# An encoder block on one core: the residuals of ten of eleven down projections, one VectorE operation for two token halves

## The chip, the cores and the metric

One Trainium2 chip, one of its cores. The metric is device microseconds of one execution, the median of three runs. TensorE's granted clock was 0.993 of full over the profiled execution.

## The reference

The program computes one layer of an encoder for two sequences (1024 tokens of 1024 channels each, float32), and a final norm. The layer has a mixing part (retention with decay over 8 heads, a pooling branch, gates, an output projection), which adds its result to x, and then the part around the change, a gated MLP with a short convolution over tokens (D_FF = 2816):

```python
h2 = (_rmsnorm(x, g_ffn) * (1.0 + scale2) + shift2).astype(dt)
up = jnp.einsum('bsd,df->bsf', h2, w_up)
up = _dwconv_centred(up, conv_w, conv_b)
act, lin = jnp.split(up, 2, axis=-1)
ffn = jnp.einsum('bsf,fd->bsd', jax.nn.gelu(act) * lin, w_down)
return x + gate2 * ffn
```

`gate2` is a vector of one number for each channel and sequence.

## The kernel before

The two sequences are worked off one after the other, each through the stages mix, mid (the second norm) and ffn. Channels lie on partitions and tokens along the free axis: `xT[seq]` holds x as 8 blocks (`d`) of 128 channels by 1024 tokens. Every float32 matrix is split into a high and a low part, and each product is made of three passes (high x high, low x high, high x low), so a product over two chunks of 128 takes 6 matmuls for each half (512) of the tokens.

In the ffn stage the 2816 inner channels are 22 sets of 128 for the activated and the linear side. A set is multiplied as 7 products (`product`, L708; line 867 is the down projection's matmul). VectorE adds the products up (L1895 to L1924), ScalarE applies the middle tap (L1348), VectorE the taps before and after (`side_before` L1932, `side_after` L1939), ScalarE the GELU (L1353), VectorE the product of both sides (`gated` L1946), and ScalarE and VectorE split the result into its high and low part (`a_high` L1364, `a_low` L1952).

Two sets make a **group** g (0 to 10) with a down projection of its own (in the texts below, group g stands for that projection): for each of the 8 channel blocks d and each half of the tokens one **row** of 6 matmuls into one 512-column bank of PSUM. Rows come as d = 0 half 0, d = 0 half 1, d = 1 half 0 and so on, 16 in all, and row r goes to bank 4 + r % 4. VectorE then adds gate2 times the bank to `xT` (`down_residual`, L1969). A row may start once the residual of the row four before it has freed its bank; this is told by the count of `res_done`:

```python
if r >= 4:
    pe.wait_ge(*res_done.at(where, r - 3))
```

Every engine works through its own fixed order. `FFN_ITEMS` sets it: the down projection of group g - 1 stands between set 2g and set 2g + 1, and the residual of group 9 and that of group 10 follow each other at the end. On VectorE the convolution of that set s = 2g isn't done when the down rows begin, and the loop around `down_residual` puts the rest between the residuals: for s > 2 `side_before` of the linear side after d = 0, `side_after` after d = 1, `gated` after d = 2 (for the first down, s = 2, both sides' taps after d = 0 to 3 and `gated` after d = 4; for the down projection of group 9 also `a_low` after d = 6). The last down projection (g = 10) has another order of rows, all d of one half first, and its own function, `last_residual` (L1977).

GpSimd and ScalarE prepare the weights beside this: they add pieces of them (L1689, L1692, L1696, L1699) and split them into high and low (L1293 on ScalarE, L1682 on GpSimd), as TensorE frees the slots. In the traces `f_w` is the split weights, `a_split` the split inner activations (`hc_lo` for the last group), `cv` the convolution, `u_sb` and `t_sb` the sums.

Of the kernel before, what the change touches and what calls it, by code (L numbers as in the profile page):

```python
# [22 lines left out]
ALU = mybir.AluOpType  # L23
# [6 lines left out]
HALF = 512  # L30
# [156 lines left out]
def encoder_program(nc, x, xt, vec, conv, w_ada, w_in, decay_f, decay_b, w_pool, w_out, w_up, w_down, consts, y):  # L187
    ctx = ExitStack()
    with ctx:  # L189
        def sb(name, shape, dt=F32, stack=ctx):  # L190
            return stack.enter_context(nc.sbuf_tensor(name, shape, dt))
# [4 lines left out]
        ps = ctx.enter_context(nc.psum_tensor("ps", [P, 4, 2 * HALF], F32))  # L196
# [6 lines left out]
        def at(name, kib, shape, dt=F32):  # L203
            return nc.alloc_sbuf_tensor_at(name, shape, dt, offset=FIXED + int(kib * 1024))
# [4 lines left out]
        modT = sb("modT", [P, N_SEQ, 48])  # L209
# [20 lines left out]
        xT = [at(f"xT{s}", (0, 112)[s], [P, KC, S]) for s in range(N_SEQ)]  # L230
# [58 lines left out]
        def tally(name, setup=0, **per):  # L289
            return Tally(sem(name), setup, **per)  # L290
# [64 lines left out]
        res_done = tally("residual_done", 4, mix=KC, ffn=2 * KC * GROUPS)  # L355
# [63 lines left out]
        down_done = tally("down_done", 0, ffn=2 * KC * GROUPS)  # L419
# [1344 lines left out]
        def _(dve):  # L1764
# [198 lines left out]
            def down_residual(where, g, d):  # L1963

                seq, r = where[1], g * KC + d
                for half in range(2):
                    cols = slice(half * HALF, (half + 1) * HALF)
                    dve.wait_ge(*down_done.at(where, 2 * r + half + 1))
                    dve.scalar_tensor_tensor(xT[seq][:, d, cols], ps[:, 2 + r % 2, cols], modT[:, seq, 40 + d:41 + d],  # L1969
                                             xT[seq][:, d, cols], ALU.mult, ALU.add).then_inc(res_done.sem, 1)  # L1970

            def last_residual(where, row):

# [119 lines left out]
            for d in range(2):  # L2093
                half = slice(d * DK, (d + 1) * DK)
                dve.tensor_scalar(pairT[half, :, T_DC:T_DC + 2], lg[half, d, :, :], float(P), None, ALU.mult)
            for h in range(2):
                half = slice(h * DK, (h + 1) * DK)
# [11 lines left out]
            for seq in range(N_SEQ):  # L2109
# [30 lines left out]
                for pr in range(PAIRS):  # L2140
                    where = ("mix", seq, pr)
# [234 lines left out]
                where = ("ffn", seq, 0)  # L2376
# [88 lines left out]
                for kind, n in FFN_ITEMS:  # L2465
# [12 lines left out]
                    elif n == GROUPS - 1:  # L2478
                        for row in range(2 * KC):
                            last_residual(where, row)  # L2480
                            beside_last(row)
                    else:
                        for d in range(KC):
                            down_residual(where, n, d)
                            if before[0] == "set" and s == 2:
                                if d < 4:
                                    (side_before, side_after)[d % 2](where, s, d // 2)
                                elif d == 4:
                                    gated(where, s)
                            elif before[0] == "set":  # L2490
                                if d == 0:
                                    side_before(where, s, 1)
                                elif d == 1:
                                    side_after(where, s, 1)
                                elif d == 2:
                                    gated(where, s)
                                elif d == 6 and n == GROUPS - 2:
                                    a_low(where, s)
# [37 lines left out]
```

## Time and profile before

| what | value |
|---|---|
| median of three runs | 2781.09 us (2780.56 to 2781.19) |
| profiled execution, its own time | 2779.62 us |
| its span, first to last instruction | 2777.6 us |
| TensorE matmuls busy | 2705.2 us (97%) |
| TensorE weight loads busy | 2192.7 us (79%) |
| VectorE busy | 1773.6 us (64%) |
| GpSimd busy | 1154.7 us (42%) |
| ScalarE busy | 827.4 us (30%) |
| DMA, mean | 64 GB/s |

The span is what lies between the first and the last instruction; the execution's own time is 2 us longer. A busy share is an average over stages. The names of the trace: PE is TensorE's matmuls, PEld its weight loads (which run beside them), DVE is VectorE, ACT ScalarE, POOL GpSimd. A row of a timeline gives start, duration, engine, line, operation, what is written and read, how many were merged into the row, and in brackets the idle time before it with who ended it. Ends of matmuls are modelled: each is drawn for 0.39 us and the next starts 0.23 us after it.

### The profile page before, as it was taken

How to read it: one execution, taken by the hardware profiler on the slowest of the kernel's cores; microseconds unless marked ns; L12 is line 12 of the kernel's file. 1: busy time of each engine (PE TensorE's matmuls, PEld its weight loads, DVE VectorE, ACT ScalarE, POOL GpSimd, SP SyncE). 2: the span in 40 equal slices, each digit the busy share in tenths (PEclk: the TensorE clock that was granted, in tenths of full speed). 3: DMA queues.
4: the chain of work that ended last, by engine and by line, in shares of the span. 5: the costliest groups of instructions: out<-in, count | busy, mean ns of one | idle time of the engine just before them, and what ended most of it. 6: DMA issues, size and time to landing. Idle time of an engine off the chain costs nothing. (4 is left out here: it accounts for less than half of the span.)

```text
span 2777.6 us, 31598 instructions
## 1 busy us (share of the span) xinstructions
PE 2705.2 (97%) x12548; PEld 2192.7 (79%) x12548; DVE 1773.6 (64%) x2221; ACT 827.4 (30%) x1090; POOL 1154.7 (42%) x722
## 2 busy tenths in 40 slices
PE   6999999999999999999999999999999999999997
PEld 3787888888778888888778888888877788888885
DVE  3653736545877777666788355463868766777767
ACT  4211111111543333333451111111145333333332
POOL 1122221222366666566552222212233666666664
PEclk9999999999999999999999999999999999999998
DMA  8403211120111221111421111102111112111211
GB/s 313 146 31 136 71 51 44 40 68 18 45 46 46 61 62 46 46 52 55 160 98 56 46 40 35 59 23 71 46 31 45 46 46 61 46 53 55 60 39 69
DMA packets 212482, 177.89 MB, mean 64 GB/s; under 512 B 9072, under 2 KB 182512, under 8 KB 210288
## 3 DMA queue, kind: packets, MB, share of 16 engines
q1 hardware_dynamic: 208880, 163.28, 18.6%
q10 hardware_dynamic: 3456, 12.58, 1.2%
q8 instruction: 101, 1.65, 0.2%
q14 instruction: 45, 0.37, 0.0%
HBM read 167.44 MB, written 8.39 MB: 63 GB/s over the span
## 5 line engine op out<-in xcount | busy, mean ns | idle before, releaser
L1682 POOL TENSOR_TENSOR f_w<-f_raw,f_w 128x512 fp32r<-128x512 f32 x376 | 543.7, 1459 | 524.4 <-ACT f_w L1293 523.6
L708 PE MATMUL ps<-hc_hi,f_w 128*128 128x512 f32 x2240 | 691.9, 390 | 1.6 <-DVE u_sb L1915 1.5
L1636 POOL TENSOR_TENSOR w_split<-w_raw,w_split 128x1024 fp32r<-128x1024 f32 x104 | 261.4, 2517 | 838.8 <-ACT w_split L1212 838.8
L672 PE MATMUL ps<-h_hi,w_split 128*128 128x512 f32 x1792 | 500.8, 395 | 0.0
L708 PEld LDWEIGHTS ps<-hc_hi,f_w 128*128 128x128 f32 x2240 | 418.6, 188 | 94.0 <-DVE u_sb L1915 6.4
L867 PE MATMUL ps<-a_split,f_w 128*128 128x512 f32 x1920 | 449.4, 392 | 13.0 <-DVE xT L1969 10.1
L867 PEld LDWEIGHTS ps<-a_split,f_w 128*128 128x128 f32 x1920 | 357.1, 188 | 102.3 <-DVE xT L1969 24.4
L708 PE MATMUL ps<-hc_lo,f_w 128*128 128x512 f32 x1120 | 435.9, 389 | 0.0
L672 PEld LDWEIGHTS ps<-h_hi,w_split 128*128 128x128 f32 x1792 | 332.1, 188 | 83.7 <-issue 17.2
L1293 ACT ACTIVATE f_w<-f_raw 128x512 fp32r<-128x512 f32 x376 | 226.0, 623 | 450.6 <-PE ps L867 209.9
L1076 PE MATMUL ps<-w_split,h_hi 128*128 128x512 f32 x1024 | 320.4, 394 | 10.0 <-DVE h_lo L1834 10.0
L672 PE MATMUL ps<-h_lo,w_split 128*128 128x512 f32 x896 | 276.5, 390 | 0.0
L1969 DVE SCALAR_TENSOR_TENSOR xT<-ps,modT,xT 128x512 f32<-128x512 f32 x320 | 228.0, 744 | 59.0 <-PE ps L867 58.9
L708 PEld LDWEIGHTS ps<-hc_lo,f_w 128*128 128x128 f32 x1120 | 210.2, 188 | 44.0
L1076 PEld LDWEIGHTS ps<-w_split,h_hi 128*128 128x128 f32 x1024 | 192.2, 189 | 55.9 <-issue 16.0
L1932 DVE SCALAR_TENSOR_TENSOR cv<-u_sb,convT,cv 128x1023 f32<-128x1023 f32 x80 | 148.1, 1852 | 85.8 <-ACT cv L1348 85.1
L1076 PE MATMUL ps<-w_split,h_lo 128*128 128x512 f32 x512 | 200.3, 391 | 0.0
L672 PEld LDWEIGHTS ps<-h_lo,w_split 128*128 128x128 f32 x896 | 168.2, 188 | 35.8
L1212 ACT ACTIVATE w_split<-w_raw 128x1024 fp32r<-128x1024 f32 x104 | 109.0, 1054 | 255.2 <-PE ps L1076 136.6
L2176 DVE TENSOR_TENSOR bufA<-ps,cst 128x512 f32<-128x512 f32 x32 | 22.1, 692 | 214.5 <-PE ps L1076 212.3
L1939 DVE SCALAR_TENSOR_TENSOR cv<-u_sb,convT,cv 128x1023 f32<-128x1023 f32 x80 | 157.4, 1967 | 2.1
L1222 ACT ACTIVATE bufB<-ps 128x1024 f32<-128x1024 f32 x32 | 32.8, 1024 | 373.4 <-PE ps L672 373.4
(206 smaller groups left out, 3315.4 us busy)
## 6 DMA issues: line engine op xcount, KB each, us to landing
f_raw<-in_w_up SPq DMA_DIRECT2D x168, 256.0 KB, 3.2
w_raw<-in_w_in SPq DMA_DIRECT2D x56, 512.0 KB, 3.8
f_raw<-in_w_down SPq DMA_DIRECT2D x88, 256.0 KB, 3.2
ada_late<-in_w_ada SPq DMA_DIRECT2D x16, 1024.0 KB, 5.4
xin<-in_x ACTq DMA_DIRECT2D x16, 512.0 KB, 8.7
ada<-in_w_ada SPq DMA_DIRECT2D x16, 512.0 KB, 11.2
w_raw<-in_w_in SPq DMA_DIRECT2D x64, 128.0 KB, 2.8
w_raw<-in_w_in SPq DMA_DIRECT2D x32, 256.0 KB, 3.3
```

Source lines behind the costliest of these rows:

```text
L672: ins = pe.matmul(ps[:, slot, b * HALF:(b + 1) * HALF], w[:, w_slot, col:col + P], a[:, k, b * HALF:(b + 1) * HALF], start=first and n == ...
L708: ins = pe.matmul(ps_row[:, half_of(PRODUCT_BANK[i])], a[:, cols], b, start=k == 0 and n == 0, stop=k == KQ - 1 and n == 2)
L867: ins = pe.matmul(ps_row[:, half_of(bank)], a[:, d * P:(d + 1) * P], b[:, half_of(half)], start=j == 0 and n == 0, stop=j == 1 and n == 2)
L1076: ins = pe.matmul(ps[:, slot, (t % 2) * HALF:(t % 2 + 1) * HALF], a[:, k, t * P:(t + 1) * P], w[:, ws, col:col + HALF], start=k == 0 and n ...
L1212: act.activation(w_hi[:, BLOCKS[where[0]][i][1], :], w_raw[:, i % 2, :], ACT.Copy).then_inc(hi_done.sem, 1)
L1222: act.activation(dst[:, :], ps[:, slot, :], ACT.Tanh, scale=0.5).then_inc(t.sem, 1)
L1293: act.activation(piece_slot(q)[:, 0, :], piece_raw(q), ACT.Copy).then_inc(piece_hi.sem, 1)
L1636: pool.tensor_tensor(w_lo[:, ws, :], w_raw[:, i % 2, :], w_hi[:, ws, :].bitcast(F32), ALU.subtract).then_inc(lo_done.sem, 1)
L1682: pool.tensor_tensor(piece_slot(q)[:, 1, :], piece_raw(q), piece_slot(q)[:, 0, :].bitcast(F32), ALU.subtract).then_inc(piece_lo.sem, 1)
L1932: dve.scalar_tensor_tensor(dst[:, 1:S], u[:, 0:S - 1], col[:, 0:1], dst[:, 1:S], ALU.mult, ALU.add).then_inc(side_tap[l].sem, 1)
L1939: dve.scalar_tensor_tensor(dst[:, 0:S - 1], u[:, 1:S], col[:, 2:3], dst[:, 0:S - 1], ALU.mult, ALU.add).then_inc(side_tap[l].sem, 1)
L1969: dve.scalar_tensor_tensor(xT[seq][:, d, cols], ps[:, 2 + r % 2, cols], modT[:, seq, 40 + d:41 + d], xT[seq][:, d, cols], ALU.mult, ALU.ad ...
```

## The change

`down_residual` does both token halves of a channel block in one operation of 1024 columns over two banks instead of one operation of 512 for each. It waits until both rows are done, and counts two on `res_done` when it ends. The last down projection is left as it is.

```diff
             def down_residual(where, g, d):
 
                 seq, r = where[1], g * KC + d
-                for half in range(2):
-                    cols = slice(half * HALF, (half + 1) * HALF)
-                    dve.wait_ge(*down_done.at(where, 2 * r + half + 1))
-                    dve.scalar_tensor_tensor(xT[seq][:, d, cols], ps[:, 2 + r % 2, cols], modT[:, seq, 40 + d:41 + d],
-                                             xT[seq][:, d, cols], ALU.mult, ALU.add).then_inc(res_done.sem, 1)
+                dve.wait_ge(*down_done.at(where, 2 * r + 2))
+                dve.scalar_tensor_tensor(xT[seq][:, d, :], ps[:, 2 + r % 2, :], modT[:, seq, 40 + d:41 + d],
+                                         xT[seq][:, d, :], ALU.mult, ALU.add).then_inc(res_done.sem, 2)
```

The first place is VectorE at the down projection of a group from 1 to 8; the rows name line, operation, what is written and read, and the semaphores waited for. Before:

```order
L1923 TENSOR_TENSOR u_sb<-u_sb,ps 128x512 [waits product6_done]
L1969 SCALAR_TENSOR_TENSOR xT_49<-ps,modT,xT_49 128x512 [waits down_done] x2
L1932 SCALAR_TENSOR_TENSOR cv<-u_sb,convT,cv 128x1023 [waits middle_tap_lin]
L1969 SCALAR_TENSOR_TENSOR xT_49<-ps,modT,xT_49 128x512 [waits down_done] x2
L1939 SCALAR_TENSOR_TENSOR cv<-u_sb,convT,cv 128x1023 [waits side_taps_lin]
L1969 SCALAR_TENSOR_TENSOR xT_49<-ps,modT,xT_49 128x512 [waits down_done] x2
L1946 TENSOR_TENSOR cv<-cv 128x1024 [waits gelu_done,side_taps_lin]
L1969 SCALAR_TENSOR_TENSOR xT_49<-ps,modT,xT_49 128x512 [waits down_done] x10
```

The same place with the change:

```order
L1923 TENSOR_TENSOR u_sb<-u_sb,ps 128x512 [waits product6_done]
L1967 SCALAR_TENSOR_TENSOR xT_49<-ps,modT,xT_49 128x1024 [waits down_done]
L1932 SCALAR_TENSOR_TENSOR cv<-u_sb,convT,cv 128x1023 [waits middle_tap_lin]
L1967 SCALAR_TENSOR_TENSOR xT_49<-ps,modT,xT_49 128x1024 [waits down_done]
L1939 SCALAR_TENSOR_TENSOR cv<-u_sb,convT,cv 128x1023 [waits side_taps_lin]
L1967 SCALAR_TENSOR_TENSOR xT_49<-ps,modT,xT_49 128x1024 [waits down_done]
L1946 TENSOR_TENSOR cv<-cv 128x1024 [waits gelu_done,side_taps_lin]
L1967 SCALAR_TENSOR_TENSOR xT_49<-ps,modT,xT_49 128x1024 [waits down_done] x5
```

Each pair of 512 columns has become one operation of 1024; nothing changed its place. The second place is VectorE at the end of group 9, where `a_low` of the last set stands among the residuals. With the change:

```order
L1946 TENSOR_TENSOR cv<-cv 128x1024 [waits gelu_done,side_taps_lin]
L1967 SCALAR_TENSOR_TENSOR xT_49<-ps,modT,xT_49 128x1024 [waits down_done] x4
L1952 TENSOR_TENSOR hc_lo_96<-cv,hc_lo_96 128x1024 [waits a_hi_done]
L1967 SCALAR_TENSOR_TENSOR xT_49<-ps,modT,xT_49 128x1024 [waits down_done]
L1975 SCALAR_TENSOR_TENSOR xT_49<-ps,modT,xT_49 128x512 [waits down_done] x4
```

Before, x8 and x2 of 128x512 stood around `a_low`. The orders of the other four engines are the same, TensorE's waits included.

## Rows read from the trace of the kernel before

**Rows 1.** Page, part 1: busy us, share of the span, instructions.
```profile
PE 2705.2 (97%) x12548; PEld 2192.7 (79%) x12548; DVE 1773.6 (64%) x2221; ACT 827.4 (30%) x1090; POOL 1154.7 (42%) x722
```

**Rows 2.** Waits of TensorE's weight loads: us in total, times, longest us.
```profile
PEld ps L867 <- DVE xT L1969: 24.4, 38, 1.5
```

**Rows 3.** Timeline of the weight loads in a regular down group.
```profile
1034.40 5.40 PEld L867 LDWEIGHTS ps<-a_split,f_w 128*128 128x128 f32 x24
1040.13 2.63 PEld L867 LDWEIGHTS ps<-a_split,f_w 128*128 128x128 f32 x12 [0.33 <-DVE xT L1969]
1043.52 6.45 PEld L867 LDWEIGHTS ps<-a_split,f_w 128*128 128x128 f32 x29 [0.76 <-DVE xT L1969]
```

**Rows 4.** Timeline of VectorE, ScalarE and GpSimd in the same group.
```profile
1039.33 1.40 DVE L1969 SCALAR_TENSOR_TENSOR xT<-ps,modT,xT 128x512 f32<-128x512 f32 x2
1039.50 1.25 ACT L1348 ACTIVATE cv<-u_sb,convT 128x1024 f32<-128x1024 f32 x1 [0.39 <-issue]
...
1040.43 1.29 POOL L1689 TENSOR_TENSOR f_raw<-f_raw 128x512 f32<-128x512 f32 x1
1040.78 2.03 DVE L1932 SCALAR_TENSOR_TENSOR cv<-u_sb,convT,cv 128x1023 f32<-128x1023 f32 x1
1041.80 2.15 POOL L1692 TENSOR_TENSOR f_raw<-f_raw 128x512 f32<-128x512 f32 x1
1042.73 1.40 DVE L1969 SCALAR_TENSOR_TENSOR xT<-ps,modT,xT 128x512 f32<-128x512 f32 x2
...
1044.05 1.27 DVE L1939 SCALAR_TENSOR_TENSOR cv<-u_sb,convT,cv 128x1023 f32<-128x1023 f32 x1
```

**Rows 5.** Line 1969: ns min/median/max, first and last start, forms.
```profile
L1969 DVE SCALAR_TENSOR_TENSOR xT<-ps,modT,xT x320: 732/744/752, 794.9 to 2734.5; 128x512 f32<-128x512 f32 x160
```

**Rows 6.** Line 1987, the residual of the mixing part, likewise.
```profile
L1987 DVE SCALAR_TENSOR_TENSOR xT<-ps,modT,xT x48: 1276/1284/1284, 203.7 to 1902.3; 128x1024 f32<-128x1024 f32 x48
```

**Rows 7.** Timeline of VectorE in the mixing part: three of line 1987 queued.
```profile
205.06 3.67 DVE L1987 SCALAR_TENSOR_TENSOR xT<-ps,modT,xT 128x1024 f32<-128x1024 f32 x3
```

**Rows 8.** Timeline of ScalarE and VectorE behind the regular group's last row.
```profile
1057.46 1.15 ACT L1293 ACTIVATE f_w<-f_raw 128x512 fp32r<-128x512 f32 x2 [6.37 <-PE ps L867]
...
1059.60 2.19 DVE L1952 TENSOR_TENSOR a_split<-cv,a_split 128x1024 fp32r<-128x1024 f32 x1 [1.39 <-ACT a_split L1364]
```

**Rows 9.** Timeline: first sums of the set before that group's even set.
```profile
1007.53 0.60 ACT L1328 ACTIVATE u_sb<-ps 128x512 f32<-128x512 f32 x1 [2.09 <-PE ps L708]
...
1008.23 0.69 DVE L1905 TENSOR_TENSOR u_sb<-u_sb,ps 128x512 f32<-128x512 f32 x1 [5.45 <-ACT u_sb L1328]
```

**Rows 10.** Timeline of group 9, first sequence.
```profile
1366.56 16.21 PEld L867 LDWEIGHTS ps<-a_split,f_w 128*128 128x128 f32 x72 [1.51 <-DVE xT L1969]
...
1367.20 1.29 DVE L1932 SCALAR_TENSOR_TENSOR cv<-u_sb,convT,cv 128x1023 f32<-128x1023 f32 x1
...
1381.18 1.22 DVE L1952 TENSOR_TENSOR hc_lo<-cv,hc_lo 128x1024 fp32r<-128x1024 f32 x1
```

**Rows 11.** Timeline of group 0, first sequence.
```profile
791.15 12.79 PEld L867 LDWEIGHTS ps<-a_split,f_w 128*128 128x128 f32 x57 [1.86 <-DVE a_split L1952]
...
794.93 1.40 DVE L1969 SCALAR_TENSOR_TENSOR xT<-ps,modT,xT 128x512 f32<-128x512 f32 x2
...
802.99 2.27 POOL L1689 TENSOR_TENSOR f_raw<-f_raw 128x512 f32<-128x512 f32 x1
...
804.84 2.60 PEld L867 LDWEIGHTS ps<-a_split,f_w 128*128 128x128 f32 x12 [0.89 <-DVE xT L1969]
805.34 1.29 POOL L1692 TENSOR_TENSOR f_raw<-f_raw 128x512 f32<-128x512 f32 x1
805.36 2.34 DVE L1939 SCALAR_TENSOR_TENSOR cv<-u_sb,convT,cv 128x1023 f32<-128x1023 f32 x1
...
808.42 4.65 PEld L867 LDWEIGHTS ps<-a_split,f_w 128*128 128x128 f32 x21 [0.98 <-DVE xT L1969]
```

## The prediction

> **What bounds the kernel now.** I read the page's busy shares first. TensorE is busy for 97% of the span and VectorE for 64% [rows 1], so the time is that of TensorE plus whatever stops it. TensorE's waits come next, read at its weight loads, because a matmul that starts late is drawn against the modelled end of the one before it and hides part of the stop. The largest entry is the changed line: the down projection waits for residuals, 38 times, 24.4 us [rows 2]. So the change touches a path that sets the end.
>
> Where do these waits stand? One down group has 16 rows of 6 matmuls, row = 2d + half. In the group at 1034 the weight loads run without a stop for 24, stop for 0.33 us, run for 12, and stop for 0.76 [rows 3]. So TensorE waits ahead of rows 4 and 6. 24 loads in 5.40 us, the last taking 0.19, give (5.40 - 0.19) / 23 = 0.227 us a matmul, 1.36 us a row, 2.72 us for two. Row r needs residual r - 4, which frees its bank. Groups 1 to 8 of each sequence look like this; of g = 0 each has two such stops and of g = 9 one, and 16 x 2 + 2 x 2 + 2 x 1 = 38 are all that [rows 2] count.
>
> What is late is VectorE. Its first residual starts at 1039.33, 4.9 us after row 0's first load, because it still had the sums of the set to do [rows 3, 4]. Rows 0 and 1 were complete long before: row 2's loads began at 1034.40 + 2.72 = 1037.12. Two halves later it must wait for ScalarE's tap (L1348, 1039.50 + 1.25 = 1040.75), and then L1932 runs for 2.03 us, where the same line takes 1.29 in group 9, as GpSimd's L1689 is running until 1041.72 [rows 4]. The next two residuals start at 1042.73, and row 6 leaves at 1043.52.
>
> **What the change costs.** It removes 320 operations of 744 ns, between 732 and 752 whatever GpSimd does beside them [rows 5], and adds 160 on 128x1024. The trace has that very form elsewhere, L1987: 1276 to 1284 ns, from two banks of PSUM and xT [rows 6]. Its pace when queued: three take 3.67 us, so (3.67 - 1.28) / 2 = 1.20 us from start to start [rows 7]. Two halves take 1.40 us, but the next operation starts 0.08 us before their end (1042.73 to 1044.05), so their pace is 1.32 [rows 4]. VectorE therefore gains 0.12 us a pair, 160 x 0.12 = 19 us in all, while the first bank of a pair comes free 1.28 - 0.74 = 0.54 us after the start, later than before. As rows 0 to 3 are complete when VectorE comes to them, the new wait for both halves costs nothing at the first two pairs.
>
> Regular group. Pair 0 runs 1039.33 to 1040.61, so row 4 starts 0.54 us later than 1040.13. L1932 can't use the 0.12 us, since it waits for ScalarE until 1040.75 in either kernel. Pair 1 starts at 1042.73 as before and ends at 1044.01, so row 6 starts at 1044.06, again 0.54 late. The delay of row 4 lies inside it and isn't added: row 6 after row 4 without a stop would be 1040.67 + 2.72 and some 0.12 of restart, 1043.5. Row 8 is free to start at 1046.9; its pair 2 starts after L1939 (1043.93 + 1.27, less the overlap) at 1045.1 and ends at 1046.4. The margin is 0.5 us, so it doesn't wait. From there each pair starts when its second row is done and ends 1.3 us later, where TensorE takes 2.72 for the two rows between. The group costs **0.54 us**, and 16 of them 8.6 us. Its ends: 0 if something hides the wait of row 6, 1.0 if row 8 waits too (both below).
>
> At the group's end the last pair ends 0.54 us later in its own right as well: 1057.46 + 0.54 (TensorE) + 1.28 = 1059.3. Its follower L1952 waits for ScalarE until 1059.60, and that chain hangs on the last row, so it moves to 1060.1 [rows 8]. Those 0.8 us of cover hold; without them the excess would go to L1952, for which nobody waits until the next group. Is the delay given back in the next sets? The chain of sums that makes VectorE late begins at L1905, which waits 5.45 us for ScalarE, and that one for TensorE [rows 9]. It is tied to TensorE's own progress, so it moves along and gives nothing back.
>
> Group 9. TensorE stops only ahead of row 4, which starts at 1366.56, behind residual 0, and so goes to 1367.10. Row 6 would then come at 1369.9, and pair 1, which starts where L1932 ends less 0.08 (1367.20 + 1.29 - 0.08 = 1368.41), ends at 1369.69: no wait, with 0.25 us to spare [rows 10]. The a_low behind pair 6 (L1952, from 1381.18) is pushed by 0.54 and by the longer pair's 0.54, so it ends at 1383.5; row 0 of the last group, from 1366.56 + 0.12 + 12 x 1.36 + 0.54 = 1383.5, needs it only at its fourth matmul, 0.7 us on. Cost 0.54, twice: 1.1 us.
>
> Group 0. TensorE stops at rows 10 and 12 instead [rows 11]. Row 4, the 22nd load of an unbroken run from 791.15, started at 791.15 + 21 x 0.227 + 0.12 = 796.05; pair 0, from 794.93, frees it at 796.26, a stop of 0.2 us. VectorE's first operations are queued without gaps there, so the 0.12 us of two pairs arrive: L1939, ScalarE's tap and the second L1932 move 0.24 us earlier in their turn. Residual 6, which freed row 10 at 804.84, started 0.79 before, at 804.05; pair 3 starts at 803.8, ends at 805.1, and row 10 starts 0.3 late. Now a close contest: L1939 (805.36) came 0.02 us behind GpSimd's L1692 (805.34) and took 2.34 us instead of 1.27 [rows 4, 11]. It will now ask at 805.0, while L1692 follows L1689 (until 805.26), which moves 0.23 earlier with ScalarE, at 805.1. If VectorE comes first, it ends a microsecond earlier, pair 4 is no longer late and row 12 starts at 805.15 + 2.85 = 808.0 instead of 808.42: a gain of 0.4. If not, pair 4 ends later than residual 8 did by 0.2 and that is lost. I take the gain, -0.8 for both sequences; the other end is +0.4.
>
> **Sum:** 8.6 + 1.1 - 0.8 = +8.9 us. The profiled execution took 2779.6 us, so its like would take 2788.5; the median shown is 1.5 higher, and the forecast for the median is 2781.1 + 8.9 = **2790.0 us**, 0.3% slower.
>
> The rows show 0.12 us saved per pair [rows 4, 7]. The Trainium skill, Perfetto Trace Analysis, section Optimizing Scalar/DVE Operations, gives some 125 ns per VectorE instruction on PSUM, and says that grouping helps where the engine is saturated. The trace agrees with the size. By that rule 160 fewer would be worth up to 20 us, 2761; what this kernel could take of it is rival 1. The same section says that where VectorE isn't saturated but causes bubbles elsewhere, breaking instructions up lets work complete sooner, and by this the change is slower; the stops of rows 4 and 6 agree [rows 3].
>
> **Rivals.** 1, not slower: VectorE's saved time reaches the path. For it: L1969, L1932 and L1939 stand nearly gap-free, 160 x 0.12 = 19 us is a lot, and the 2.03 us of L1932 hold 0.75 us of waiting for GpSimd, which an earlier issue could avoid. It decides where L1932 is issued before GpSimd's L1689 at 1040.43. Then pair 1 would end 0.75 us sooner, which covers the 0.54; but row 4 alone holds row 6 to 1043.5, where it was. So at best the 16 groups cost nothing, and with groups 0 and 9 the time is 2781.1 + 0.3 = 2781.4. Against it: ScalarE's tap comes 0.3 us after L1689's start, and the change doesn't move it. To be faster by more than 0.2% the later sets would have to fall into a better rhythm of VectorE and GpSimd, of which no row speaks. Chance 0.07, of it 0.03 for faster.
>
> 2: half of it is given back. Row 4's stop overlaps row 6's, and if the real release of the first bank is earlier than the profile's end of an operation, or the chain of sums starts from something that doesn't move, the groups cost 0.2 to 0.3: 16 x 0.25 + 0.3 = +4.3, 2785.4. Against it: the matmul follows the end of the residual by 0.05 us in each stop. Chance 0.09.
>
> 3: the wait spreads to row 8. If L1939 meets GpSimd it could take as much longer as L1932 did, 0.75 us, pair 2 ends at 1047.2 and row 8 loses another 0.3 us; by the 2.34 of group 0 it would be 0.6, and I take 0.45. It decides from 0.5 us of lateness; L1692 ends at 1043.95 and L1939 is now issued at 1043.93, so they touch. 16 x 1.0 + 0.3 = +16, 2797. Against it: no other work of GpSimd's follows in that view. Chance 0.08.
>
> That the change doesn't do what it says is excluded by the order of instructions.
>
> **Numbers.** Forecast 0.76, with its own range of 2787.5 to 2792.5 (group 0 either way, 0.1 us a group). Rivals 0.07, 0.09, 0.08. The range of 2784.5 to 2796 holds the forecast, most of rival 2 and the milder half of 3. 0.2%, 5.6 us, is about what a measurement of this kernel can tell from no change; slower begins at 2786.7. Slower: 0.76 + 0.08 + 0.02 of rival 2 = 0.86; same 0.11; faster 0.03.
>
> **What would show it.** Residuals: 160 of 1.28 us. In a regular group weight loads stop ahead of rows 4 and 6, the first for about 0.9 us where it was 0.33, the second unchanged near 0.76, none at row 8; a group's loads take 0.54 us longer from the first to the last. In group 0 the second L1939 falls from 2.34 to 1.3 us. TensorE's stops for residuals grow from 24.4 to some 33 us (18 x 0.54 more, less in group 0). I am wrong if row 6's stop is gone, if L1932 starts earlier against row 0, or if the growth isn't in these stops.

## The result and the profile after

| | before | with the change |
|---|---|---|
| median of 11 runs | 2781.19 us (2779.43 to 2784.59) | 2788.0 us (2786.64 to 2790.58) |
| ratio, 95% interval | | 1.0024 (1.0015 to 1.0033) |
| profiled execution, own time | 2779.62 us | 2789.56 us |

The change makes the kernel slower by 6.8 us, 0.24%; the interval is 4.2 to 9.2 us. The forecast was 2790.0 us.

The page's busy shares and the waits of TensorE's weight loads, with the change, answer to [rows 1, 2] (waits: us in total, times, longest):

```profile
PE 2707.8 (97%) x12548; PEld 2194.3 (79%) x12548; DVE 1748.4 (63%) x2061; ACT 827.2 (30%) x1090; POOL 1149.8 (41%) x722
```

```profile
PEld ps L867 <- DVE xT L1967: 32.7, 38, 2.1
```

VectorE issues 160 instructions less and is busy for 25 us less, and the kernel is slower. TensorE stops the same 38 times, but for 32.7 us instead of 24.4. The same regular group in the view of the weight loads shows where, against [rows 3]:

```profile
1036.19 5.40 PEld L867 LDWEIGHTS ps<-a_split,f_w 128*128 128x128 f32 x24
1042.44 2.59 PEld L867 LDWEIGHTS ps<-a_split,f_w 128*128 128x128 f32 x12 [0.85 <-DVE xT L1967]
1045.82 6.24 PEld L867 LDWEIGHTS ps<-a_split,f_w 128*128 128x128 f32 x28 [0.78 <-DVE xT L1967]
```

Measured from the first load, row 4 starts after 6.25 us (5.73 before) and row 6 after 9.63 (9.12 before), and from there the loads run on. The group costs 0.51 us. The engines around it, against [rows 4]:

```profile
1041.11 1.28 DVE L1967 SCALAR_TENSOR_TENSOR xT<-ps,modT,xT 128x1024 f32<-128x1024 f32 x1
1041.28 1.24 ACT L1348 ACTIVATE cv<-u_sb,convT 128x1024 f32<-128x1024 f32 x1 [0.39 <-issue]
1042.20 1.28 POOL L1689 TENSOR_TENSOR f_raw<-f_raw 128x512 f32<-128x512 f32 x1
...
1042.55 2.02 DVE L1932 SCALAR_TENSOR_TENSOR cv<-u_sb,convT,cv 128x1023 f32<-128x1023 f32 x1 [0.17 <-ACT cv L1348]
1043.57 2.15 POOL L1692 TENSOR_TENSOR f_raw<-f_raw 128x512 f32<-128x512 f32 x1
1044.49 1.27 DVE L1967 SCALAR_TENSOR_TENSOR xT<-ps,modT,xT 128x1024 f32<-128x1024 f32 x1
1045.69 1.27 DVE L1939 SCALAR_TENSOR_TENSOR cv<-u_sb,convT,cv 128x1023 f32<-128x1023 f32 x1
```

Pair 0 ends at 1041.11 + 1.28 = 1042.39 and row 4's load starts at 1042.44. The 0.12 us that VectorE saved became a wait of 0.17 us for ScalarE's tap ahead of L1932. Pair 1 ends at 1045.76, row 6's load starts at 1045.82. The whole new line, and VectorE's waits ahead of it (source view and waits view):

```profile
L1967 DVE SCALAR_TENSOR_TENSOR xT<-ps,modT,xT x160: 1269/1280/1284, 795.8 to 2743.8; 128x1024 f32<-128x1024 f32 x160
```

```profile
DVE xT L1967 <- PE ps L867: 102.6, 76, 1.8
```

Before, VectorE waited 58.9 us for TensorE ahead of its residuals; now it is 102.6. Its whole idle time (span less busy time) is 1039.2 us instead of 1004.0: 35.2 more, which are the 25.2 of busy time saved and the 10.0 by which the span is longer. What the merged operations save is waited out.

Group 0 of the first sequence, against [rows 11]:

```profile
792.01 4.65 PEld L867 LDWEIGHTS ps<-a_split,f_w 128*128 128x128 f32 x21 [1.86 <-DVE a_split L1952]
...
797.12 8.04 PEld L867 LDWEIGHTS ps<-a_split,f_w 128*128 128x128 f32 x36 [0.46 <-DVE xT L1967]
...
805.83 1.27 DVE L1939 SCALAR_TENSOR_TENSOR cv<-u_sb,convT,cv 128x1023 f32<-128x1023 f32 x1
805.94 2.31 POOL L1692 TENSOR_TENSOR f_raw<-f_raw 128x512 f32<-128x512 f32 x1
805.96 8.03 PEld L867 LDWEIGHTS ps<-a_split,f_w 128*128 128x128 f32 x36 [0.80 <-DVE xT L1967]
```

A small stop is new ahead of row 4, the one ahead of row 12 is gone, since L1939 now comes 0.11 us ahead of GpSimd's L1692 and takes 1.27 us instead of 2.34; GpSimd waits instead. Row 12's load, the 13th of the 36, comes at 808.59, 16.58 us after the fourth load of the group; before it was 17.26 us (from 791.15 to 808.42). Of these 0.68 us a little is lost again behind row 12, because the first six loads behind a stop are faster than others (1.27 us to the next row instead of 1.36), and row 12 no longer stands behind one. From its first load to its last the group takes 24.30 us instead of 24.91: group 0 gains 0.6 us.

Group 9 and the start of the last group, against [rows 10]:

```profile
1371.51 16.21 PEld L867 LDWEIGHTS ps<-a_split,f_w 128*128 128x128 f32 x72 [2.04 <-DVE xT L1967]
...
1372.83 1.28 DVE L1967 SCALAR_TENSOR_TENSOR xT<-ps,modT,xT 128x1024 f32<-128x1024 f32 x1
...
1386.74 1.22 DVE L1952 TENSOR_TENSOR hc_lo<-cv,hc_lo 128x1024 fp32r<-128x1024 f32 x1
1387.76 3.36 PEld L867 LDWEIGHTS ps<-hc_lo,f_w 128*128 128x128 f32 x15
```

One stop, 0.53 us longer than before, then 72 loads in a row, and `a_low` ends in time for the last group.

### The profile page after: what moved, and what is told of

Read it like the earlier page. It is cut to its first block and busy times, and to the rows that moved or that the text cites. A ratio compares the mean times of both kernels' runs of the same rounds, so it can differ in the third digit from the quotient of the medians.

```text
span 2787.6 us, 31598 instructions
## 1 busy us (share of the span) xinstructions
PE 2707.8 (97%) x12548; PEld 2194.3 (79%) x12548; DVE 1748.4 (63%) x2061; ACT 827.2 (30%) x1090; POOL 1149.8 (41%) x722
## 5 line engine op out<-in xcount | busy, mean ns | idle before, releaser
L867 PEld LDWEIGHTS ps<-a_split,f_w 128*128 128x128 f32 x1920 | 357.1, 188 | 110.4 <-DVE xT L1967 32.7
L1967 DVE SCALAR_TENSOR_TENSOR xT<-ps,modT,xT 128x1024 f32<-128x1024 f32 x160 | 204.6, 1279 | 102.6 <-PE ps L867 102.6
L1932 DVE SCALAR_TENSOR_TENSOR cv<-u_sb,convT,cv 128x1023 f32<-128x1023 f32 x80 | 148.0, 1850 | 88.3 <-ACT cv L1348 88.3
L1939 DVE SCALAR_TENSOR_TENSOR cv<-u_sb,convT,cv 128x1023 f32<-128x1023 f32 x80 | 155.2, 1940 | 2.1
```

Source lines behind the costliest of these rows:

```text
L867: ins = pe.matmul(ps_row[:, half_of(bank)], a[:, d * P:(d + 1) * P], b[:, half_of(half)], start=j == 0 and n == 0, stop=j == 1 and n == 2)
L1932: dve.scalar_tensor_tensor(dst[:, 1:S], u[:, 0:S - 1], col[:, 0:1], dst[:, 1:S], ALU.mult, ALU.add).then_inc(side_tap[l].sem, 1)
L1939: dve.scalar_tensor_tensor(dst[:, 0:S - 1], u[:, 1:S], col[:, 2:3], dst[:, 0:S - 1], ALU.mult, ALU.add).then_inc(side_tap[l].sem, 1)
L1967: dve.scalar_tensor_tensor(xT[seq][:, d, :], ps[:, 2 + r % 2, :], modT[:, seq, 40 + d:41 + d], xT[seq][:, d, :], ALU.mult, ALU.add).then_i ...
```

## The experiments

All times are against the kernel before, timed on the same chip in the same five rounds: one set of rounds for the first four kernels, one for the last four. The view of each is the timeline of TensorE's weight loads in the group g = 4 of the first sequence, unless said otherwise.

### Late wait

```diff
                 for half in range(2):
                     cols = slice(half * HALF, (half + 1) * HALF)
-                    dve.wait_ge(*down_done.at(where, 2 * r + half + 1))
+                    dve.wait_ge(*down_done.at(where, 2 * r + 2))
```

> Two halves as two operations, as before, but each waits for both rows. My theory (the whole cost is that a pair's first bank comes free 0.54 us later where VectorE is late, and waiting for both rows costs nothing): 0 against before, within 1 us; the stops ahead of rows 4 and 6 stay at about 0.3 and 0.76 us. Rival (the wait for the second row is what costs): +3 us or more, with stops ahead of other rows.

Measured: 2780.78 against 2781.55 us, ratio 1.0002 (0.9993 to 1.0011).

```profile
1034.57 5.40 PEld L867 LDWEIGHTS ps<-a_split,f_w 128*128 128x128 f32 x24
1040.27 2.59 PEld L867 LDWEIGHTS ps<-a_split,f_w 128*128 128x128 f32 x12 [0.29 <-DVE xT L1969]
1043.66 6.45 PEld L867 LDWEIGHTS ps<-a_split,f_w 128*128 128x128 f32 x29 [0.80 <-DVE xT L1969]
```

Row 6 starts 9.09 us after the first load, as before. The interval of the time alone (-2 to +3 us) touches the least that the rival asks; what puts it out is that no stop stands ahead of another row and the loads of the 16 regular groups take as long as before, within 0.1 us in all. Waiting for both rows costs nothing.

### Only the first pair, only the second, only the rest

Each is the kernel before with the merged form for some d. The first has the condition shown, the second `d == 1` and the third `d >= 2` in its place:

```diff
                 seq, r = where[1], g * KC + d
+                if d == 0:
+                    dve.wait_ge(*down_done.at(where, 2 * r + 2))
+                    dve.scalar_tensor_tensor(xT[seq][:, d, :], ps[:, 2 + r % 2, :], modT[:, seq, 40 + d:41 + d],
+                                             xT[seq][:, d, :], ALU.mult, ALU.add).then_inc(res_done.sem, 2)
+                    return
```

> Only the pair of d = 0 is one operation. Theory (row 4's delay lies inside row 6's stop): in groups 1 to 8 the stop ahead of row 4 grows to 0.87 and that ahead of row 6 shrinks to about 0.2, row 6 starts where it did, so 0; group 9 +0.54 each; group 0 between -0.5 and +0.1 each; in all 0 to +1.3 us. Rival (each late bank costs its own 0.54): +9.7 us.

Measured: 2781.89 against 2781.55 us, ratio 1.0001 (0.9992 to 1.0010).

```profile
1034.20 5.40 PEld L867 LDWEIGHTS ps<-a_split,f_w 128*128 128x128 f32 x24
1040.44 2.62 PEld L867 LDWEIGHTS ps<-a_split,f_w 128*128 128x128 f32 x12 [0.84 <-DVE xT L1968]
1043.29 6.67 PEld L867 LDWEIGHTS ps<-a_split,f_w 128*128 128x128 f32 x30 [0.24 <-DVE xT L1974]
```

Row 4 is late by half a microsecond (6.24 us after the first load), the stop ahead of row 6 shrinks from 0.76 to 0.24, and row 6 starts at 9.09 us as ever. The first pair's delay costs nothing in a regular group: it lies inside a later stop.

> Only the pair of d = 1 is one operation. Theory: row 4 as before, row 6 starts 0.54 us later in the 16 regular groups (stop 1.3 us instead of 0.76), +8.6; group 9 +0.3 each, group 0 between -0.5 and 0 each; in all +8.3 to +9.3 us. Rival (cost is shared between the first two pairs): half of that, about +4.5.

Measured: 2789.32 against 2781.55 us, ratio 1.0029 (1.0017 to 1.0040), +7.8 us.

```profile
1035.43 5.40 PEld L867 LDWEIGHTS ps<-a_split,f_w 128*128 128x128 f32 x24
1041.14 2.59 PEld L867 LDWEIGHTS ps<-a_split,f_w 128*128 128x128 f32 x12 [0.32 <-DVE xT L1974]
1045.07 6.00 PEld L867 LDWEIGHTS ps<-a_split,f_w 128*128 128x128 f32 x27 [1.33 <-DVE xT L1968]
```

Row 4 is on time, row 6 comes at 9.64 us instead of 9.12. One merged pair of eight, with the other seven as before, carries as much loss as all eight. The loads of the 16 regular groups take 8.6 us longer in all, as forecast; the median's +7.8 lies a little under the forecast's range. The rival of a shared cost is out.

> The pairs of d = 2 to 7 are one operation each, d = 0 and 1 stay split. Theory: row 6 starts as before, so row 8 is not covered by row 6's delay as it is in the changed kernel: pair 2 ends at 1046.52 against row 8's 1046.38, a new stop of 0.1 to 0.2 us in 16 groups, +3.0 us; group 9 +0.1 each, group 0 -0.4 to +0.2 each; in all +2.5 to +3.5 us. Rival (only rows 4 and 6 can cost): -0.8 to +0.4 us.

Measured: 2788.22 against 2781.55 us, ratio 1.0025 (1.0016 to 1.0034), +6.7 us: more than either side said.

```profile
1036.29 5.40 PEld L867 LDWEIGHTS ps<-a_split,f_w 128*128 128x128 f32 x24
1041.98 2.60 PEld L867 LDWEIGHTS ps<-a_split,f_w 128*128 128x128 f32 x12 [0.29 <-DVE xT L1974]
1045.38 2.61 PEld L867 LDWEIGHTS ps<-a_split,f_w 128*128 128x128 f32 x12 [0.80 <-DVE xT L1974]
1048.49 3.52 PEld L867 LDWEIGHTS ps<-a_split,f_w 128*128 128x128 f32 x16 [0.50 <-issue]
```

VectorE in the same stretch, its third pair:

```profile
1047.10 1.27 DVE L1968 SCALAR_TENSOR_TENSOR xT<-ps,modT,xT 128x1024 f32<-128x1024 f32 x1
```

The stop ahead of row 8 is there, and it costs more than forecast. The pair ends at 1048.37 and the load starts at 1048.49, 0.12 us on, where rows 4 and 6 start 0.05 us after their residual. Row 8 waits for two more semaphores than those (its weights' two parts). Both had long come: GpSimd's last split of weights before it ended at 1042.34. That they account for the other 0.07 us is argued, not shown.

Row 8 starts 12.20 us after the first load, close to the 12.12 + 0.05 that the forecast's own numbers give. What the forecast had wrong is where row 8 stood without a stop: it took 1046.38, 11.98 us after the first load, and in the kernel before row 8's load comes at 11.76. So row 8 is 0.44 us late and not 0.2. From the first load to the last the 16 regular groups take 0.39 us more on average, 6.2 in all, which is most of the 6.7. In the changed kernel this loss doesn't add to the other, since row 6's delay covers it.

### Another order on VectorE

If row 6 pays because residual 2 stands behind L1932, which waits for ScalarE and then for GpSimd, then moving it ahead must give the stop back, with the split residuals of before and with the merged ones. The first kernel has the split form, the second the changed `down_residual`:

```diff
-                                if d == 0:
+                                if d == 1:
                                     side_before(where, s, 1)
-                                elif d == 1:
+                                elif d == 2:
                                     side_after(where, s, 1)
-                                elif d == 2:
+                                elif d == 3:
                                     gated(where, s)
```

> The kernel before with another order on VectorE: both first pairs of residuals ahead of the linear side's taps, the tap before after d = 1, the tap after after d = 2, gated after d = 3; residuals split. Theory (what row 6 waits for is VectorE's queue, above all the tap that waits for ScalarE and GpSimd ahead of residual 2): residual 2 ends at 1041.4, row 6 needs it at 1042.96, so its stop of 0.76 us goes, 0.56 us a group, -9.0 us in all; row 4 as before, groups 0 and 9 the same. Rival (the stop only moves, to row 8 or to the next set, since gated and the taps come later): 0 to -3 us with a new stop ahead of row 8 or a later one in the sets.

Measured: 2768.98 against 2781.05 us, ratio 0.9955 (0.9943 to 0.9968), -12.1 us.

```profile
1032.54 5.40 PEld L867 LDWEIGHTS ps<-a_split,f_w 128*128 128x128 f32 x24
1038.23 9.87 PEld L867 LDWEIGHTS ps<-a_split,f_w 128*128 128x128 f32 x44 [0.29 <-DVE xT L1969]
```

VectorE and GpSimd in the same stretch:

```profile
1037.43 2.72 DVE L1969 SCALAR_TENSOR_TENSOR xT<-ps,modT,xT 128x512 f32<-128x512 f32 x4
...
1039.92 1.29 POOL L1692 TENSOR_TENSOR f_raw<-f_raw 128x512 f32<-128x512 f32 x1
1040.07 2.22 DVE L1932 SCALAR_TENSOR_TENSOR cv<-u_sb,convT,cv 128x1023 f32<-128x1023 f32 x1
1042.21 1.40 DVE L1969 SCALAR_TENSOR_TENSOR xT<-ps,modT,xT 128x512 f32<-128x512 f32 x2
```

Four residuals now fill the time in which VectorE would have waited for the tap, and the stop of row 6 is gone; it didn't come back at row 8 or later. Row 6's load comes 8.35 us after the first instead of 9.12, and from the first load to the last the group takes 21.72 us instead of 22.41: 0.69 us a group, 11.1 in 16. I had counted a restart behind the stop as part of what stays, and so 0.56.

> The changed kernel (all pairs in one operation) with that same order. Theory: the stop ahead of row 4 stays at 0.87 us, that ahead of row 6 goes; 0.54 us of delay against before is made up by the missing stop, so 16 groups are worth -0.1 each against before, group 9 +0.54 each, group 0 -0.6 each: -2 us against before, about 9 us under the changed kernel. Rival (the merged operation costs by itself wherever it stands): no gain of more than 3 us over the changed kernel.

Measured: 2778.91 against 2781.05 us, ratio 0.9992 (0.9983 to 1.0001), -2.1 us. The changed kernel stands 6.8 us over its own kernel before, so the order is worth 8.9 us to it.

```profile
1033.87 5.40 PEld L867 LDWEIGHTS ps<-a_split,f_w 128*128 128x128 f32 x24
1040.11 9.39 PEld L867 LDWEIGHTS ps<-a_split,f_w 128*128 128x128 f32 x42 [0.83 <-DVE xT L1967]
```

Merging all pairs costs here what the late row 4 costs, 0.54 us a group, and again no more. The loss belongs to the place of a pair in the queue, not to the merged operation as such.

### Merging where nobody waits

That order, with the pairs of d = 0 and 2 split in groups 1 to 9 and all others merged:

```diff
                 seq, r = where[1], g * KC + d
+                if d not in (0, 2) or not g:
+                    dve.wait_ge(*down_done.at(where, 2 * r + 2))
+                    dve.scalar_tensor_tensor(xT[seq][:, d, :], ps[:, 2 + r % 2, :], modT[:, seq, 40 + d:41 + d],
+                                             xT[seq][:, d, :], ALU.mult, ALU.add).then_inc(res_done.sem, 2)
+                    return
```

> That order, and one operation for a pair except d = 0 and d = 2 of groups 1 to 9, which TensorE waits for soonest. Theory: row 4 as before, row 6 without a stop as in the split kernel with this order, group 0 -0.6 each as in the changed kernel: -10.2 us against before, 1 us under the split kernel with this order. Rival (merging is worth nothing anywhere): the same time as the split kernel with this order, within what can be told, and group 0's TensorE time as before.

Measured: 2768.79 against 2781.05 us, ratio 0.9955 (0.9942 to 0.9967), -12.3 us.

```profile
1033.47 5.40 PEld L867 LDWEIGHTS ps<-a_split,f_w 128*128 128x128 f32 x24
1039.12 9.85 PEld L867 LDWEIGHTS ps<-a_split,f_w 128*128 128x128 f32 x44 [0.25 <-DVE xT L1974]
```

The time can't be told from the split kernel with this order (2768.98 us). The traces tell them apart in group 0, where this kernel merges all pairs (first sequence):

```profile
806.67 1.27 DVE L1939 SCALAR_TENSOR_TENSOR cv<-u_sb,convT,cv 128x1023 f32<-128x1023 f32 x1
806.78 2.32 POOL L1692 TENSOR_TENSOR f_raw<-f_raw 128x512 f32<-128x512 f32 x1
```

As in the changed kernel, L1939 comes 0.11 us ahead of L1692 and row 12 doesn't stop. From the first load to the last, group 0 takes 24.29 and 24.01 us in the two sequences, and 24.88 and 24.63 in the split kernel with this order: 0.6 us less in each. The rival's second half, group 0 as before, is out; that this microsecond also stands in the time is not shown. In the regular groups both kernels take 21.72 us from the first load to the last, so merging is free where no row waits.

### The first pair ahead of the last sum

```diff
                 sum_u22(where, s)
+                if 2 < s < SETS - 2 and s % 2 == 0:
+                    down_residual(where, s // 2 - 1, 0)
                 sum_u21(where, s)
...
                         for d in range(KC):
-                            down_residual(where, n, d)
+                            if d or n in (0, GROUPS - 2):
+                                down_residual(where, n, d)
```

> The mixed kernel, and in groups 1 to 8 the residuals of d = 0 stand ahead of the last sum of the set (L1923) instead of behind it. Theory: residual 0 ends 0.6 us earlier, the short stop ahead of row 4 (0.33 us between loads) goes, 0.19 us a group, -3.0 us more, -13 us against before. Rival (the sum that is pushed back by 1.3 us delays ScalarE's tap and with it L1932, and the stop comes back at row 6 or 8): no gain over the mixed kernel, or a loss.

Measured: 2763.92 against 2781.05 us, ratio 0.9939 (0.9927 to 0.9952), -17.1 us.

```profile
1030.95 15.60 PEld L867 LDWEIGHTS ps<-a_split,f_w 128*128 128x128 f32 x69
```

The loads of the group run without a stop through this whole stretch. In the 16 regular groups they take 14.1 us less than before, and in group 0 of both sequences 1.2 less; the other 1.8 us of the measured 17.1 (its interval is 13.4 to 20.3) are not accounted for. The rival is out. It is the fastest version, 17.1 us under the kernel before, where the changed one is 6.8 over it.

## Why the prediction was right, and where it was off

**What bounds.** TensorE, stopped by late residuals ahead of rows 4 and 6: shown by the changed kernel's loads, and by the orders that take the stops away and are faster.

**The price of a late bank.** Taken from line 1987 as 1.28 - 0.74 = 0.54 us. The new line takes 1.280 us, and row 6 is 0.51 us late in the group shown. Over the 16 regular groups, first load to last, that makes 8.2 us against the 8.6 of the sum.

**Not added twice.** Row 4's delay inside row 6's stop: shown by the kernels with only the first pair (0) and only the second pair (+7.8 us).

**Free wait for both rows.** Shown by the late wait.

**The restart.** This step failed, though the forecast survived it. The prediction adds some 0.12 us where loads run on behind a stop, so that a row comes 2.72 + 0.12 = 2.84 us after the row two before it. [Rows 3, 11] speak against it: the 12 loads behind a stop last 2.63 and 2.60 us. In the changed kernel with the other order, row 4's load comes 6.24 us after the first and row 6's, without a stop, at 8.87, 2.63 later. Loads behind a stop are 0.1 us faster for one row, not 0.12 slower. So every place without a stop was put about 0.2 us too late, and every margin there was too wide. In group 0 row 4 came 0.44 us late where the prediction has 0.2, which a later stop covers. The step made the sum's term for group 0 too small, and the later pairs of their own and the other orders missed by it as well.

**Row 8 doesn't stop.** It holds in the changed kernel, with a margin of 0.3 us where I had 0.5: pair 2 ends 11.96 us after the group's first load and row 8's load comes at 12.27. The margin comes from a row 6 that is itself late; without that delay the later pairs cost 6.7 us by themselves.

**Group 9.** +0.54 each; the stop grew by 0.53. That row 6 added nothing was luck in part: of the margin of 0.25 us nothing was left. In the first sequence pair 1 ends at 1374.10 and row 6's load comes at 1374.16, 0.05 us later, as if it waited, and 2.64 us after row 4, as if it did not; in the second it is the same to a hundredth.

**Group 0.** The term of the sum that was mis-sized most: -0.4 in each sequence, and it was -0.6. Row 10 came 13.95 us after the fourth load, where the prediction has 805.15 - 791.15 = 14.0; row 12 came 2.63 us behind it, where the prediction adds 2.85, and that is the difference. The step that decides the term, the contest with GpSimd for 0.02 us, went as forecast. Row 12 has no stop in the five kernels whose pairs of d = 2 and 3 are merged in group 0, and it has one in the five where they are split, in both sequences of each. My reading, which no run parts further: the saving of the pairs ahead of ScalarE's tap moves GpSimd along with VectorE, and it is the pair directly ahead of L1939, d = 3, whose 0.12 us turns a lag of 0.02 into a lead. The kernel with only the first pair merged lost the contest (timeline of GpSimd and VectorE, group 0):

```profile
805.08 1.30 POOL L1692 TENSOR_TENSOR f_raw<-f_raw 128x512 f32<-128x512 f32 x1
805.09 2.37 DVE L1939 SCALAR_TENSOR_TENSOR cv<-u_sb,convT,cv 128x1023 f32<-128x1023 f32 x1
```

It came 0.01 us behind and paid 2.37 us; in the changed kernel it came 0.11 us ahead and paid 1.27. The Trainium skill, SBUF — State Buffer, section Who interferes with whom, says that a VectorE instruction with two SBUF inputs contends with a GpSimd instruction that reads SBUF, that the order of issue decides who blocks, and that one with at most one SBUF input, outside the 2-port modes, doesn't contend. All three agree here: L1939 as just shown, and the residual, which reads one operand from PSUM, stayed between 1269 and 1284 ns in 160 places.

**Nothing given back.** It held. The first load of the group g = 4 came at 1036.19 instead of 1034.40, 1.79 us later: 0.86 from before the first changed instruction, less 0.60 in group 0, and 3 x 0.51 in groups 1 to 3, which makes 1.79. And the stops that the other orders took away stayed away in the times.

**The sum.** 8.2 + 1.1 - 1.2 = +8.1 us in the ten groups of both sequences, forecast +8.9, measured as a median +6.8 (4.2 to 9.2). The two profiled executions differ by 9.9 us. Part of that is no effect of the change: group 0's fourth load comes at 792.01 instead of 791.15, 0.9 us late before the first changed instruction has run. The 1.3 us between the 8.1 of the traces and the 6.8 of the medians lie within the interval and weren't followed further.

The rivals. 1: VectorE's saving reached the path only in group 0. Its bound was too tight by the restart: it says that a late row 4 alone holds row 6 where it was, and with the other order row 6 came at 8.87 us, 0.26 before its place in the kernel before. 2: half given back, no. 3: row 8 didn't stop in this kernel. What the rival asks for did happen, since L1939 started at 1045.69, 0.03 us before the recorded end of GpSimd's L1692 (1043.57 + 2.15 = 1045.72), but it took 1.27 us as if alone.

## What to carry to other kernels

Merging two operations saves their owner time but releases the first result later. Before merging, look who waits for the first half and how late the owner is when it gets there; a pair for which nobody waits can be merged freely, and one ahead of the last stop of a stretch costs its full extra length at every turn. One ahead of a stop that a later stop covers costs nothing. A stop that a queue causes is better treated by the order of the queue: look for the operation that waits for someone else ahead of a result that is overdue.

## What was not expected of the hardware

TensorE's loads restart 0.05 us after the end of the residual they wait for, but 0.12 us after it ahead of row 8, in all 20 groups of the kernel with only the later pairs merged. Row 8 also waits for its weights' two semaphores, though both had come; that this is the reason is not shown. The first row behind a stop then takes 1.27 us to the next where others take 1.36. And a difference of 0.1 us in the order in which VectorE and GpSimd ask moved a whole microsecond from one to the other (L1939 2.37 or 1.27 us, L1692 1.30 or 2.31 us).
